# Self-attention scores of a two-block transformer: order of the score and forget-gate matmuls within a head pair

**Profiler page.** One profiled execution on the slowest core, in us unless ns is written; L12 is line 12 of the kernel. 1 busy time (PEld: TensorE's weight loads), 2 busy tenths in 40 slices (PEclk: granted clock), 3 DMA queues, 4 the chain that ended last, 5 costly groups with the idle time before them and its releaser, 6 DMA issues.

```text
span 1603.9 us, 25659 instructions
## 1 busy us (share of the span) xinstructions
PE 1583.0 (99%) x10434; PEld 1454.3 (91%) x10434; DVE 928.4 (58%) x932; ACT 704.5 (44%) x735; POOL 51.8 (3%) x76
## 2 busy tenths in 40 slices
PE   9999999999999999999999999999999999999997
PEld 8888999989999999989999998999999989899996
DVE  5566755566555644665665556555554576465555
ACT  5444443354434443444544445444443444354433
POOL 0210000000000000000100001000000000000000
PEclk9999999999999998999999999999999899999999
DMA  9545455545555542343455555555453245245552
GB/s 382 176 142 190 154 193 196 185 157 210 183 183 184 187 181 105 132 158 132 158 184 183 183 185 187 194 186 192 167 202 132 106 158 184 106 168 193 189 184 105
DMA packets 39644, 279.63 MB, mean 174 GB/s; under 512 B 4368, under 2 KB 4624, under 8 KB 6160
## 3 DMA queue, kind: packets, MB, share of 16 engines
q1 hardware_dynamic: 38848, 275.27, 47.8%
q10 hardware_dynamic: 720, 3.29, 0.6%
HBM read 277.49 MB, written 1.05 MB: 174 GB/s over the span
## 4 chain that ended last, share of the span: by engine, by line
PE 97%; DVE 1%; issue 1%; ACT 0%; DMA 0%; POOL 0%; POOLq 0%; DVEq 0%; ACTq 0%
PE ps L326 94%; PE ps L467 2%; PE ps L495 0%; DVE res L1326 0%; DMA res<-x_in 0%; DVE Pb L1306 0%; PE ps L476 0%; DVE xT_lo L1154 0%; DVE PTb L1303 0%; DVE w_lo L1147 0%; PE ps L457 0%; ACT Pb L1116 0%; DVE qk_tok L1645 0%; POOL stat L1675 0%; DVE Vx L1273 0%
## 5 line engine op out<-in xcount | busy, mean ns | idle before, releaser
L1147 DVE TENSOR_TENSOR w_lo<-raw,w_hi 128x2048 fp32r<-128x2048 f32 x252 | 576.4, 2291 | 344.2 <-ACT w_hi L817 343.7
L817 ACT ACTIVATE w_hi<-raw 128x2048 fp32r<-128x2048 f32 (+1 forms) x255 | 484.7, 1901 | 436.7 <-PE ps L326 426.1
L326 PE MATMUL ps<-xT_hi,w_hi 128*128 128x256 f32 x2304 | 651.2, 286 | 0.0
L326 PE MATMUL ps<-xT_hi,w_lo 128*128 128x256 f32 x2304 | 649.8, 285 | 0.0
L326 PE MATMUL ps<-xT_lo,w_hi 128*128 128x256 f32 x2304 | 622.0, 286 | 0.9 <-DVE w_lo L1147 0.5
L326 PEld LDWEIGHTS ps<-xT_hi,w_hi 128*128 128x128 f32 x2304 | 447.1, 194 | 1.7
L326 PEld LDWEIGHTS ps<-xT_hi,w_lo 128*128 128x128 f32 x2304 | 446.9, 194 | 1.7
L326 PEld LDWEIGHTS ps<-xT_lo,w_hi 128*128 128x128 f32 x2304 | 431.4, 194 | 1.4 <-issue 0.7
L326 PE MATMUL ps<-w_hi,sT_hi 128*128 128x512 f32 x576 | 185.7, 391 | 0.8 <-DVE Vx L1273 0.8
L326 PE MATMUL ps<-w_lo,sT_hi 128*128 128x512 f32 x576 | 184.9, 390 | 0.0
L326 PE MATMUL ps<-w_hi,sT_lo 128*128 128x512 f32 x576 | 184.7, 389 | 0.0
(11 more groups left out here) (164 smaller groups left out, 905.7 us busy)
## 6 DMA issues: line engine op xcount, KB each, us to landing
raw<-stream_in SPq DMA_DIRECT2D x256, 1024.0 KB, 4.8
kTx<-mem_in ACTq DMA_DIRECT2D x2, 1024.0 KB, 5.7
res<-x_in SPq DMA_DIRECT2D x2, 512.0 KB, 4.9
kTx<-mem_in SPq DMA_DIRECT2D x1, 1024.0 KB, 8.1
cu<-gate_bias_in SPq DMA_DIRECT2D x1, 1024.0 KB, 12.9
qk_tok<-post_gain_in ACTq DMA_DIRECT2D x1, 1024.0 KB, 4.8
out<-Vx SPq DMA_DIRECT2D x2, 512.0 KB, 3.1
cst<-consts_in SPq DMA_DIRECT2D x1, 512.0 KB, 6.4
```

The lines of the kernel that those rows point to most:

```text
L326: return nc.tensor.matmul(bank_ap, lh, rh, start=start, stop=stop)
L817: nc.scalar.activation(w_hi[:, slot(c), 0:width], raw[:, slot(c), 0:width], copy).then_inc(unit_hi, 1)
L1147: nc.vector.tensor_tensor(w_lo[:, slot(c), :], raw[:, slot(c), :], w_hi[:, slot(c), :].bitcast(F32), sub).then_inc(unit_lo, 1)
```

**Timings so far.**

| | before |
|---|---|
| time, median of 3 runs | 1598.56 us (1594.23 to 1604.83) |
| profiled execution: its own time | 1604.83 us |
| profiled execution: span, first to last instruction | 1603.9 us |
| TensorE matmul busy | 1583.0 us (99%) |
| VectorE, ScalarE busy | 928.4 us (58%), 704.5 us (44%) |
| chain that ended last | PE 97%, DVE 1%, issue 1% |
| score matmuls of 128 columns, records | 48, 9.8 us busy, mean 322 ns |
| score matmuls of 256 columns, records | 48, 14.6 us busy, mean 435 ns |
| forget-gate matmuls of 128 / 256 columns, records | 16 / 16, 5.2 / 6.8 us busy, mean 328 / 422 ns |
| mean granted TensorE clock | 0.985 |
| first layer, stretches at clock 0.50 that begin in or right behind the scores of pairs 0, 1, 2, 3 | about 3.4, 6.8, 3.4, 3.4 us |

**Computes.**

```python
# first block, 1 layer: one block of 256 keys, so only the causal scores with ALiBi remain
s_own = jnp.einsum('bhqd,bhkd->bhqk', qc, k_own) - slope * dist[None, None]
s_own = jnp.where((ks[None, :] <= tq[:, None])[None, None], s_own, NEG)
...
# second block, 2 layers: forgetting attention
def forgetting_attention(q, k, v, log_f):
    ...
    c = jnp.cumsum(log_f, axis=1).transpose(0, 2, 1)
    ...
        s = jnp.einsum('bhqd,bkhd->bhqk', q_i, k, preferred_element_type=jnp.float32) * scale
        s = s + cq_i[..., None] - c[:, :, None, :]
        s = jnp.where(mask, s, -jnp.inf)
        p = jax.nn.softmax(s, axis=-1)
        return jnp.einsum('bhqk,bkhd->bqhd', p.astype(v.dtype), v)
```

**Change tried.**

`scores` gives its matmuls in another order: first the four score matmuls, query tile by query tile with the two heads taking turns, then the four forget-gate matmuls, head by head. Only the first score matmul into each bank has `start` set now; the other one writes columns that its bank has not been written in since then. The number, the shapes and the operands of the matmuls are the same.

```diff
             def scores(hp, forget):
 
-                for e in range(2):
-                    rows = slice(e * DH, e * DH + DH)
-                    for t, (o0, nk) in enumerate(((0, P), (P, S))):
-                        o = ps[:, 4 + e, o0:o0 + nk]
-                        last = mm(o, qT[rows, hp, t * P:(t + 1) * P], kT[rows, hp, 0:nk], True, not forget)
-                        if forget:
-                            last = mm(o, sel_r[:, 2 * hp + e, :], cT[:, 0:nk], False, True)
+                for t, (o0, nk) in enumerate(((0, P), (P, S))):
+                    for e in range(2):
+                        rows = slice(e * DH, e * DH + DH)
+                        last = mm(ps[:, 4 + e, o0:o0 + nk], qT[rows, hp, t * P:(t + 1) * P], kT[rows, hp, 0:nk],
+                                  t == 0, not forget and t == 1)
+                if forget:
+                    for e in range(2):
+                        for t, (o0, nk) in enumerate(((0, P), (P, S))):
+                            last = mm(ps[:, 4 + e, o0:o0 + nk], sel_r[:, 2 * hp + e, :], cT[:, 0:nk], False, t == 1)
                 return last
```

**Effect.**

| | before | after |
|---|---|---|
| time, median (4 runs each) | 1599.22 us (1594.23 to 1604.83) | 1576.78 us (1574.89 to 1581.89) |
| profiled execution: its own time, span | 1604.83 us, 1603.9 us | 1577.22 us, 1575.4 us |
| mean granted clock of the profiled execution | 0.985 | 0.996 |
| one score group of the layers (pair 0) | 3.13 us | 1.42 us |

A forecast was written before the change was run, and what follows sets the result against it. TensorE was taken to bound the kernel where the change acts. From 1598.6 us, 13 us for the layer groups, 0.5 us for the first block and 12 us for the clock were subtracted, giving 1573 us, range 1565 to 1587.

The forecast's parts named there:

- TensorE bounds the end: Whole kernel: TensorE 99% busy, 97% of the chain of waits; shorter score groups reach the end unless the softmax limits.
- The step between 64 and 128 rows costs about 0.2 us: Layers' score groups: each switch between 64-row score and 128-row gate matmuls costs about 0.2 us.
- The new group: Each of 8 layer score groups: 1.5 us instead of 3.13, saving about 1.6 us each, 13 us in all.
- fewer steps: Layers' score groups: eight steps between 64-row and 128-row work per group before, two after, at about 0.2 us each.
- 0.9 us for the scores: New layer group: its four score matmuls, sized from the first block, where the same four without gate matmuls take 0.93 us.
- Taking turns in the first block gains 0.5 us: First block: alternating heads overlap more on different row halves, perhaps 0.1 us in each of 4 groups, 0.5 us.
- The clock comes back: Behind the layers' groups: the short group keeps the granted clock up, regaining 12 of 17 us lost in two layers.

**Why the prediction was right, and which of its terms was too large.**

The change was measured at 1576.78 us against 1599.22 us, ratio 0.9866 (0.9837 to 0.9896). The prediction said 1573 us, 1565 to 1587.

**The main cause.** Before, each of the eight groups of the two layers sent TensorE from 64-row score matmuls to 128-row gate matmuls and back, seven steps inside a group, with the two heads of the pair kept apart by them. The group took 3.13 us and takes 1.42 us with the scores ahead of the gates. That is 1.71 us at full clock in each of 8 groups, 13.7 us. The rest of the 22.4 us between the medians, some 6 to 9 us, is clock that is no longer lost: behind pair 0's group of the first layer the granted clock was 0.54 for 3.70 us and is 1.00 now.

**TensorE bounds the end: right.** It stayed at 99% busy and 97% of the chain of waits, and 29 us less of TensorE's busy time are 28.5 us less of span in the two profiled executions. The softmax behind the groups did not become the limit: the transposes of pair 0's probabilities start 5.75 us behind the group, without a wait, 0.13 us after the matmul ahead of them. But the room shrank. ScalarE's exp of that pair ended 3.8 us ahead of the transposes before and ends 1.1 us ahead of them now.

**The step between 64 and 128 rows costs about 0.2 us: right, a little less.** With the gate matmuls placed after each query tile, two steps more than in the change, the group took 1.76 us, so 0.17 us a step. With the gate matmuls cut to the 64 rows of their head (which leaves out the gate term of the odd heads) and the order of before kept, the group took 1.41 us and the kernel 1578.82 us. So it is the number of rows and not the change between fp32 and fp32r that costs. The Trainium skill, TensorEngine Tiling (Array Packing), section Key Properties, says that a change of the tiling mode drains the engine; by that rule a step costs and the 64-row order does not, and both runs agree (0.17 us a step, and 1.41 us for a group without one inside).

**The new group: foreseen at 1.5 us, measured 1.42; its saving foreseen at 13 us, measured 13.7. The reason given for it, fewer steps, carries only part.** Six steps fewer (eight before, counting the one into the group, two after; three of the six in each direction) are 6 x 0.17 = 1.0 us of the 1.71. The other 0.7 us fits the second head: a round of all four scores costs 0.66 us with both heads beside each other (from the kernel that did the scores three times), and before they ran one behind the other. This split is worked out; no run took the steps away and kept the heads apart. The prediction had the second head in its 0.9 us for the scores, read off the first block, without naming it, and so its saving came out right although the steps that it named are worth less.

**Taking turns in the first block gains 0.5 us: wrong, it gains nothing.** The group of the first block takes 0.86 us to the next unit's first matmul before and after. With the scores ahead of the gates but head by head, without taking turns, the layers' group took 1.43 us and the kernel 1579.24 us. The step that failed is the thought that the order of the heads decides whether they overlap. The trace of before has the four 128-column passes of both heads start ahead of head 0's 256-column ones, against the order of the program. The Trainium skill, TensorE: Matmul & The Clock Gate, section The mechanism, says that matmuls start and end strictly in order and only weight loads are pulled ahead; for matmuls on different halves of the rows this trace shows starts in another order (four records of 128 columns ahead of the first of 256), and the measurement decides.

**The clock comes back: right in kind, but put too large.** It was put at 12 us, and 6 to 9 us came, by two ways of working it out; the interval of the ratio, 17 to 26 us less 13.7, allows 3 to 12 us. In the profiled pair it looks larger. The stretch from pair 0's scores to the first score matmul of the cross-attention shrank in the first layer from 145.99 to 131.52 us, 14.5 us, of which the four groups are 6.8 us and the clock the other 7.6 us (the prediction had 8.5), 15 us in both layers. What was mis-sized is the execution it was read from. The profiled one had a mean granted clock of 0.985 and took 1604.83 us. In 27 other executions of the kernel before, those at 0.995 took 1592.8 us, and those at 0.988, the most frequent, 1601.2 us. At 0.995 the changed kernel took 1576.4 us in its one execution, and the head-by-head one 1578.4 us in its two: so the change takes away 14 to 16 us at like clock, and the rest of the 22.4 us, 6 to 8 us, is what the typical execution no longer loses to the clock. (The other way is 22.4 less the 13.7 us of the groups, 9 us.)

**What let the clock fall.** It was neither the group's length nor its steps alone. Groups stretched to 3.62 us with seven steps inside, and to 3.39 us with one, kept the clock at 1.00 behind them, with the kernel at 1595.1 and 1592.4 us, where the longer group by itself accounts for the time (8 x 2.20 = 17.6 us and 8 x 1.97 = 15.8 us over 1576.8). Both had the heads beside each other and more matmuls in the time: 25 and 38 records against 13 in the 3.13 us of before. So the dips go with a group in which TensorE is counted busy and starts few matmuls; that this is their cause is what is left over, not shown. The Trainium skill, TensorE: Matmul & The Clock Gate, section A second HAM failure mode: psum-queue depth-cycling, tells of short pauses between groups of matmuls that make the clock swing between its two levels. The swing is seen here, from 1.00 in pair 0's group to 0.54 behind it, but whether the steps are such pauses the trace does not show, since it counts TensorE busy through them, and the group of 3.62 us with as many steps inside did not have it. No run changed the number of matmuls in the old group alone, or the order of the heads alone with the steps kept, and why a fifth of the executions of the kernel before keep their clock with the same program stays open.

**What to carry to other kernels.**

On a TensorE-bound kernel, look at each place where matmuls on a part of the rows alternate with full-height ones: read the distance between their starts, and collect the part-height ones of all row halves ahead of the full-height ones, or cut the full-height ones to the same rows where their data allows; the order of the heads among themselves can be left alone. Look at the granted clock behind such a place too, since half as much again hung on it here. Look as well at how much room the step behind has: here it shrank from 3.8 to 1.1 us. Before sizing a clock term from one profile, compare its time with the median of the runs: this profile was 6 us above it, and by the medians the clock term came out 3 to 6 us too large.

**What the runs showed that was not expected.**

- Matmuls on different row halves did not keep the order of the program: in the first block both heads' 128-column passes had started, 4 records, before the first of the 256-column ones.
- The two directions of a step do not cost the same. The group with the gate matmuls after each query tile took 1.76 us, below the 1.8 to 2.0 expected, and done twice 3.62 us, so the step from gate to score matmuls between its halves cost 0.10 us. A pair of steps cost 0.34 us, which leaves, as an estimate, 0.24 us for the step from score to gate matmuls.
- Executions of one and the same kernel differed in mean granted clock from 0.984 to 0.995 and in time from 1608.2 to 1592.0 us, in one line: about 1.3 us for each 0.001 of clock.
